# Seven mixer turns: the split of the na-gate weights is issued earlier on ScalarE and VectorE

## The diff under test

In the turns that are not the last, ScalarE's `split_hi(MN)` moves from behind the second `tr_high` to ahead of the first gate's evacuation (`branch(i, F_MR, 0, first)`), and VectorE's `split_low(MN)` moves from behind the second `tr_low` to ahead of the first `maxima`. Nothing else changes.

```diff
@@ scalar, turn
                     v_high(i)
                     conv_in(2)
                     load_tanh(i)
+                    split_hi(MN, raw_count(MN, i))
                     branch(i, F_MR, 0, first)
                 else:
                     branch(i, LAST_MR + 1, 1, False)
...
                 if last:
                     branch(i, LAST_MN + 1, 3, False, F_ps)
                 else:
-                    split_hi(MN, raw_count(MN, i))
                     branch(i, F_MR + 1, 1, first)
@@ vector, turn
                 normalize_keys(i, 1)
                 normalize_queries(i, 1)
+                if not last:
+                    split_low(MN, i)
                 dve.wait_ge(bias_done, i * 3 + 3)
                 for u in range(2):
                     dve.wait_ge(qk_done, i * ATT + u + 1)
...
                     maxima(i, u)
                 v_low(i)
                 tr_low(i, JOBS_B)
-                if not last:
-                    split_low(MN, i)
                 for u in range(ATT):
                     probT_low(i, u)
```

## The program it belongs to

```python
xr, kx, vx, gx, qx, mrx, mnx = jnp.split(xn @ w_in[l], list(IN_SPLITS), axis=-1)
...
y_na_x = neighborhood_attention(rope_2d(qx, row_pos, col_pos), qx, rope_2d(kx, row_pos, col_pos),
                                vx, kc, vc, na_rpb[l])
...
merged = jax.nn.sigmoid(g_rnn) * (y_rnn @ w_rnn_out) + jax.nn.sigmoid(g_na) * (y_na @ w_na_out)
```

## The kernel as it stood

| what | value |
|---|---|
| time, median of 3 runs | 2131.47 us (2130.02 to 2133.41) |
| profiled execution: time | 2128.76 us |
| profiled execution: span | 2126.9 us |
| PE (TensorE) busy | 2051.1 us, 96% |
| DVE (VectorE) busy | 1628.0 us, 77% |
| ACT (ScalarE) busy | 1072.5 us, 50% |
| granted clock of TensorE | 0.997 |

### Profiler output for the unedited kernel

The page is one execution under the profiler, slowest core; times in us unless marked ns, Lnnn a source line. Parts: engine busy times, 40 slices in busy tenths (PEclk is TensorE's granted clock), DMA queues, the critical chain, the costliest instruction groups (busy, mean ns, idle before and its releaser), DMA issues.

```text
span 2126.9 us, 28320 instructions
## 1 busy us (share of the span) xinstructions
PE 2051.1 (96%) x10618; PEld 1739.8 (82%) x10618; DVE 1628.0 (77%) x2809; ACT 1072.5 (50%) x1631; POOL 492.8 (23%) x377
## 2 busy tenths in 40 slices
PE   5999999999999999999998899999999999999999
PEld 1878888988988889888887788887788888887887
DVE  6688598596885985859859866767998888877766
ACT  3466666665676657656666621002444334434332
POOL 0031130222212212212123010000124442115550
PEclk9999999999999999999999999999999999999999
DMA  8421211112012120120111385453347764239663
GB/s 328 112 64 41 62 51 47 47 53 70 30 41 72 40 73 20 53 70 30 43 50 69 106 310 193 144 188 131 89 134 197 183 176 118 94 122 335 226 205 126
DMA packets 105576, 241.65 MB, mean 114 GB/s; under 512 B 27264, under 2 KB 32768, under 8 KB 104960
## 3 DMA queue, kind: packets, MB, share of 16 engines
q1 hardware_dynamic: 74304, 191.08, 26.4%
q0 software_dynamic: 14592, 44.05, 8.0%
q10 hardware_dynamic: 16544, 4.72, 1.0%
HBM read 203.11 MB, written 63.96 MB: 126 GB/s over the span
## 4 chain that ended last, share of the span: by engine, by line
PE 77%; DVE 13%; ACT 4%; issue 2%; ACTq 0%; DVEq 0%
PE banks L47 14%; PE banks L49 14%; PE banks L48 14%; PE banks L991 4%; PE banks L862 4%; PE banks L864 4%; PE banks L863 4%; PE banks L895 3%; PE banks L2269 3%; PE banks L2270 3%; PE banks L2271 3%; DVE probT_low L1494 2%; PE banks L953 2%; DVE prob L1486 2%; PE banks L935 1%
## 5 line engine op out<-in xcount | busy, mean ns | idle before, releaser
L47 PE MATMUL banks<-qh,xnh 128*128 128x384 f32 (+1 forms) x640 | 223.3, 349 | 0.3 <-PEq L216 0.3
L862 PE MATMUL banks<-xnh,wh 128*128 128x512 f32 (+1 forms) x536 | 211.3, 394 | 3.2 <-ACT stage L1097 2.9
L49 PE MATMUL banks<-qh,xnl 128*128 128x384 f32 (+1 forms) x640 | 207.7, 325 | 0.0
L48 PE MATMUL banks<-ql,xnh 128*128 128x384 f32 (+1 forms) x640 | 207.6, 324 | 0.0
L864 PE MATMUL banks<-xnh,wl 128*128 128x512 f32 (+1 forms) x536 | 204.5, 381 | 0.0
L863 PE MATMUL banks<-xnl,wh 128*128 128x512 f32 (+1 forms) x536 | 204.1, 381 | 0.0
L1494 DVE TENSOR_TENSOR probT_low<-banks,probT_high 128x512 fp32r<-128x512 f32 (+2 forms) x256 | 138.9, 583 | 56.2 <-ACT probT_high L1165 55.2
L1165 ACT CAST probT_high<-banks 128x512 fp32r<-128x512 f32 (+2 forms) x256 | 117.0, 510 | 60.3 <-PE banks L953 51.4
L47 PE MATMUL banks<-yh,wh 128*128 128x512 f32 x372 | 145.0, 390 | 0.9 <-DVE wl L2471 0.9
L48 PE MATMUL banks<-yl,wh 128*128 128x512 f32 x372 | 145.0, 390 | 0.0
L49 PE MATMUL banks<-yh,wl 128*128 128x512 f32 x372 | 144.9, 390 | 0.0
(11 more groups left out here) (396 smaller groups left out, 6015.9 us busy)
## 6 DMA issues: line engine op xcount, KB each, us to landing
raw<-w_ff SPq DMA_DIRECT2D x33, 512.0 KB, 5.7
down_d<-w_down POOLq DMA_DIRECT2D x66, 256.0 KB, 6.9
raw<-w_fm SPq DMA_DIRECT2D x32, 512.0 KB, 6.7
extras<-h_d SPq DMA_DIRECT2D x55, 256.0 KB, 3.9
raw<-w_qkv SPq DMA_DIRECT2D x24, 512.0 KB, 3.9
raw<-w_mix SPq DMA_DIRECT2D x24, 512.0 KB, 4.8
h_d<-conv_d SPq DMA_DIRECT2D x21, 512.0 KB, 3.2
raw<-w_modT SPq DMA_DIRECT2D x16, 512.0 KB, 4.6
```

What stands on the lines that cost most here:

```text
L47: pe.matmul(out, w_hi(k), x_hi(k), start=(k == 0), stop=False)
L48: pe.matmul(out, w_hi(k), x_lo(k), start=False, stop=False)
L49: last = pe.matmul(out, w_lo(k), x_hi(k), start=False, stop=(k == chunks - 1))
L862: pe.matmul(out, fh[:, s, k, :], xnh[:, k, c0:c1], start=(k == 0), stop=False)
```

## On the chip

Run time stayed within half a per cent, up by 0.23%.

The changed kernel took 2135.71 us (median of 16 runs, 2133.84 to 2140.61), the kernel before 2131.43 us on the same chips (16 runs, 2128.49 to 2133.41). The ratio is 1.0023, with a 95% interval of 1.0017 to 1.003: 4.3 us slower. The profiled execution took 2135.01 us, its span was 2133.2 us, TensorE was busy for 2053.9 us (96%), VectorE for 1631.8 us (76%), ScalarE for 1073.7 us (50%), and the granted clock was 0.996.

A forecast was written before the change was run, and what follows sets the result against it. TensorE was taken to bound the mixer nearly everywhere, stopping once a turn where the change acts. Gains and delays nearly cancelled: -0.2 to +0.3 us per turn, times seven, -1.5 to +2 us; forecast 2131.3 us, range 2128 to 2135.

The forecast's parts named there:

- The place of TensorE's stop, and the chain behind it: TensorE stops once a turn, 1.27 us at 594.48, for VectorE's first low part of the transposed probabilities, behind a ScalarE-VectorE chain.
- ScalarE's copy goes for nothing into idle time: ScalarE's moved MN copy, 1.06 us, fits free into its 4.11 us idle ahead of the first gate's evacuation at 584.46.
- The first exponential comes about 1.0 us later: VectorE's first bounds end at 585.91, not 584.68; ScalarE's first exponential waits until about 585.95, delaying later ScalarE work and query split.
- -1.23 + 1.0 on VectorE, -1.06 + 1.0 on ScalarE, with -0.2 to +0.3 us allowed for the first tile's transposes: Sum per turn: VectorE about 0.2 us earlier, second exponential hardly moves; allowing for transposes, seven turns give -1.5 to +2 us.
- The strongest way to a slower time: the transposes wait for the delayed query split, 1.0 us a turn undiluted, 2138.5 us: First exponential's delay reaches the loop through TensorE's transposes, seven turns losing 1.0 us each; slower by over 0.2%: chance 0.08.

## Review

### Why the prediction was wrong

The main cause: VectorE's split of MN, put ahead of the first bounds (VectorE's minima, for which ScalarE's first exponential waits), made VectorE's split of the transposed queries end 1.36 us later than before, where it had 0.61 us to spare. TensorE, which did not wait for it before, now starts the first tile's transposes 0.75 us late; ScalarE's copies and the second exponential stand behind those, and the second transposes come 0.64 us later. These times are of turn 3, and turns 1 to 6 agree within 0.02 us. The turn grew by 0.67 us, and the kernel went from 2131.43 to 2135.71 us. Most of it is VectorE waiting for GpSimd in the delayed bound: with GpSimd's two operations at that place cut to one column, the query split was 0.92 us late and the turn lost 0.20 us. That the loss passes through the query split is shown by a change of order on ScalarE: with the crossed copy of the keys moved behind the query copies, and nothing else altered, the first exponential was as late as ever, but the query split was only 0.78 us late, and the kernel took 2132.09 us (before: 2130.88 in the same runs).

**"The place of TensorE's stop, and the chain behind it": right.** The change acts on the one stop per turn ahead of the second transposes, 1.27 us before. The stop before had two arms close together, VectorE's and that of the second exponential: with ScalarE's copy moved alone, the stop was 1.29 us and the time 2131.38 us (before: 2131.82), with the other arm named. What could be won there was small: with both pieces taken away the second transposes came 2.68 us behind the first, in place of 2.79.

**"ScalarE's copy goes for nothing into idle time": right.** With it alone the ratio was 1.0 [0.9992, 1.0009], and its 1.04 us lie in what was 4.11 us of idle time.

**"The first exponential comes about 1.0 us later": the right mechanism, but mis-sized; it was 1.34 us, and this is the term that carried the time out of the stated range.** The forecast added the split's 1.23 us to the bound's time and let the rest of the work keep its length. But the later bound's last step, a minimum over one column, now fell into GpSimd's operation on the gate, which starts when ScalarE has evacuated it, and took 0.59 us in place of 0.16. With GpSimd's two operations cut to one column the minimum took 0.16 us, the first exponential was 0.90 us late, and the kernel took 2132.99 us, 1.2 us more than before in the same runs, in place of 4.3. So about 3 us come from this overlap, which the sum put at nothing. The same cut in the kernel before changed nothing (2131.01 against 2131.82 us), because there, in turns 1 to 6, the minimum was over before GpSimd's operation began (584.68 and 585.20 in turn 3).

**"-1.23 + 1.0 on VectorE, -1.06 + 1.0 on ScalarE, with -0.2 to +0.3 us allowed for the first tile's transposes": this step failed: it had the path wrong.** It treated the two engines' sums as the path and gave the arm through TensorE an allowance instead of a sum. That arm sets the end: late query split, first transposes, ScalarE's copies of the transposed probabilities, second exponential, second transposes. The second exponential does not start when ScalarE has done its earlier work; it stands behind copies that wait for TensorE. It was said to hardly move and moved by 0.87 us. Had the slack been read (the query split ended at 590.93, TensorE came at 591.69, and 0.15 us lie between the two where one waits for the other), 1.0 us of delay less 0.61, less the 0.1 us won behind it, would have given 0.3 us a turn and some 2 us in all, about 2133.4 us: slower than forecast, but inside its range of 2128 to 2135. The rest is GpSimd's.

**"The strongest way to a slower time: the transposes wait for the delayed query split, 1.0 us a turn undiluted, 2138.5 us": the way was right, the price too high.** It charged the whole delay and no slack, and had the delay too short by GpSimd's part: 1.36 us less 0.61 and less 0.11 make the 0.64 us by which the second transposes were late.

A third order says the same from another side: with the split behind the first two bounds but still ahead of the query split, the first exponential was on time and the kernel took 2137.27 us, since now the value split ran into GpSimd's second operation (2.33 us in place of 1.49). With GpSimd cut, that order took 2131.55 us (before: 2130.88).

### What to carry to other kernels

Work that is taken from the end of a chain and put at its head pays only if every product behind it had slack; read for each the time from its end to its first use, and take the smallest. Here the moved 1.2 us met a slack of 0.6 us, and the end that was relieved could give back only 0.1 us a turn, so there was little to win and something to lose. And before a VectorE operation is moved by a microsecond, look at what GpSimd does at the new place, and at what the operations behind it move into: a minimum of 0.16 us became one of 0.59 us.

### What the runs showed of the hardware

A VectorE operation can wait for GpSimd inside its own recorded duration, without any idle time ahead of it. The minimum over 128x1 elements, 0.16 us elsewhere, took 0.59 us and ended at 589.56 with GpSimd's operation (589.55); with that operation cut to one column it took 0.16 us again. The same is in the trace of the kernel before, in turn 0, VectorE first and GpSimd second:

```profile
162.77 0.55 DVE L1489 TENSOR_TENSOR stat<-stat 128x1 f32<-128x1 f32 x1
```

```profile
162.27 1.04 POOL L803 TENSOR_TENSOR stage<-stage,one 128x512 f32<-128x512 f32 x1 [10.35 <-ACT stage L1097]
```

It ends at 163.32, GpSimd's at 163.31. The other way round, GpSimd waits: its second operation took 1.04 us in the change and 2.38 us before, where it began at 586.31 together with VectorE's value split of 1.49 us (both of GpSimd's operations in turn 3 before):

```profile
585.20 1.04 POOL L803 TENSOR_TENSOR stage<-stage,one 128x512 f32<-128x512 f32 x1 [11.55 <-ACT stage L1097]
586.31 2.38 POOL L806 TENSOR_TENSOR stage<-stage,half_one 128x512 f32<-128x512 f32 x1
```

Not every VectorE operation is touched: the bound's reduction at 588.24, with one input in PSUM (`banks`) and one in SBUF (`bias`), kept its 0.69 us although GpSimd worked from 588.51 on.

The Trainium skill, in "SBUF — State Buffer", sections "SBUF: two separate sides" and "Who interferes with whom", states that a VectorE instruction with two SBUF inputs contends with a GpSimd instruction that reads SBUF, that the one that starts first holds the shared ports for its whole length, and that a VectorE instruction with at most one SBUF input, outside the modes that use two ports, does not contend. The traces agree: the minimum and the value split have two inputs in SBUF and were stretched to 0.59 and 2.33 us, the reduction has one and stayed at 0.69 us.
